# Where the sample tokens' cache fetch, the first gate products and one query conversion stand in a hybrid decoder step on 8 cores

## The edit

The list of steps is edited around head 0's pieces. The split step of two weight chunks, and the eviction of the first gate product, go behind the first two of head 0's pieces; the product itself stays where it was on TensorE ("ahead" issues it there). The samples' fetch becomes a step of its own behind the five pieces. The third gate product joins the second ahead of the turns, so that head 0's parts carry six gates and not seven, with none at part 5. The conversion of the second pair of query rows goes from part 5 to part 6 of head 0.

```diff
-    fill = {(h, part): [gates[2 + 7 * h + n]] for h in range(2) for n, part in enumerate((0, 1, 2, 3, 5, 6, 7))}
+    fill = {(h, part): [gates[3 + 6 * h + n]] for h, places in enumerate(((0, 1, 2, 3, 6, 7), (0, 1, 2, 3, 5, 6, 7)))
+            for n, part in enumerate(places)}
...
-    s += [("sample_tokens",), ("value", "b", 1, 8)] + gates[:1] + [("piece", 0, n) for n in range(len(DCHUNKS))]
-    s += [("exp", 0), ("recip", "b", 0)]
-    s += gates[1:2]
+    s += [("sample_tokens",), ("value", "b", 1, 8), ("ahead", gates[0]), ("piece", 0, 0), ("piece", 0, 1)]
+    s += [("splits_among_pieces",), gates[0]] + [("piece", 0, n) for n in range(2, len(DCHUNKS))]
+    s += [("sample_fetch",), ("exp", 0), ("recip", "b", 0)] + gates[1:3]
...
-                s += [("query_rows", 1)] if (h, part) == (0, len(DCHUNKS)) else []
+                s += [("query_rows", 1)] if (h, part) == (0, 6) else []
...
-        step = steps[place]
-        at.setdefault(("splits_before_keys",) if step == ("key", "a", 1, 0, 0) else step, []).append(n)
+        elsewhere = {("key", "a", 1, 0, 0): ("splits_before_keys",), ("ahead", ("gates", 0)): ("splits_among_pieces",)}
+        at.setdefault(elsewhere.get(steps[place], steps[place]), []).append(n)
...
             act.activation(s_own[:, :], ps[0:NB, 5, 0:NHA + 3 * HPG], ACT.Copy).then_inc(tok_ev, 1)
+
+        def act_sample_fetch(act):
             wait_rows_free(act)
             act.wait_ge(qn_out, 16)
             for b in range(NB):
...
+                elif kind == "sample_fetch":
+                    act_sample_fetch(act)
```

## The program it belongs to

```python
def layer_prompt(x, p, rel_bias):          # layer_sample is the same for 8 single tokens with caches
    x = half_ffn(x, ...)                                         # FFN 1
    h = rmsnorm(x, p['mix_pre_g'])
    qa, ka, va, logf, qb, kb, vb, ga, gb = in_projection(h, p['w_in'], p['b_f'])
    o_a = fox_prompt(qa, ka, va, logf)                           # branch a, 8 heads
    for g, (window, dil) in enumerate(DIL_PAIRS):                # branch b, 3 groups x 4 heads
        parts.append(dilated_prompt(qb[:, :, hs], kb[:, :, hs], vb[:, :, hs],
                                    group_bias(rel_bias, g, window, dil), window, dil))
    o_b = combine_groups(parts, x.dtype)
    x = merge_branches(x, o_a, o_b, ga, gb, ...)                 # (ga*(o_a@w_a) + gb*(o_b@w_b)) @ w_out
    x = half_ffn(x, ...)                                         # FFN 2

def dilated_core(q, kv_g, bias, valid):
    s = jnp.einsum('bqhd,bqjhd->bqhj', q, kv_g[:, :, :, 0]).astype(jnp.float32) + bias
    s = jnp.where(valid[None, :, None, :], s, NEG_INF)
    m = jnp.max(s, axis=-1)
    e = jnp.exp(s - m[..., None])
    ...
```

## Where the time went without the edit

| what | value |
|---|---|
| median of 3 runs (lowest to highest) | 1333.03 us (1332.63 to 1423.57) |
| the profiled execution's own time | 1331.28 us |
| its span (slowest core, core 2) | 1329.4 us |
| spans of the 8 cores | 1326.2 to 1329.4 us |
| busy: PE, PEld, DVE, ACT, POOL | 94%, 82%, 53%, 36%, 12% |

### One profiled run, no edit

How to read it: one execution, slowest core, us unless ns; L and a number is a source line. 1 busy time by engine, 2 the same in 40 slices (tenths; PEclk the granted TensorE clock), 3 DMA queues, 4 the chain that set the end, 5 groups by cost and what they waited for, 6 DMA issues and landing times. The chain is left out here.

```text
span 1329.4 us, 17531 instructions; the slowest of 8 cores (1326.2 to 1329.4 us)
## 1 busy us (share of the span) xinstructions
PE 1254.5 (94%) x6926; PEld 1083.6 (82%) x6926; DVE 706.4 (53%) x1091; ACT 482.0 (36%) x847; POOL 162.3 (12%) x210
## 2 busy tenths in 40 slices
PE   6999999999999999999999899899999688889996
PEld 6788777777788888888888787798989687789996
DVE  6645252524253434343446786746454584668873
ACT  5321111111111111111125775444433353567773
POOL 0130100101101012101000000100001541301100
PEclk9999999999999999999999999999999797799999
DMA  6121233333321513111122443312133865648982
GB/s 222 51 66 51 52 70 65 75 64 67 60 70 48 118 57 111 48 48 48 48 83 93 129 75 96 102 49 90 37 113 111 227 175 170 175 143 260 286 261 49
DMA packets 45644, 138.41 MB, mean 104 GB/s; under 512 B 10219, under 2 KB 13965, under 8 KB 44595
## 3 DMA queue, kind: packets, MB, share of 16 engines
q1 hardware_dynamic: 31856, 113.27, 28.2%
q0 software_dynamic: 9152, 20.03, 7.9%
q10 hardware_dynamic: 4556, 3.99, 1.6%
HBM read 130.17 MB, written 9.75 MB: 105 GB/s over the span
## 5 line engine op out<-in xcount | busy, mean ns | idle before, releaser
L692 PE MATMUL ps<-h,w_hi 128*128 128x512 f32 (+2 forms) x832 | 327.3, 393 | 3.3 <-DVE w_lo L639 2.3
L693 PE MATMUL ps<-h,w_hi 128*128 128x512 f32 (+2 forms) x832 | 326.1, 392 | 0.0
L639 DVE TENSOR_TENSOR w_lo<-w_raw,w_hi 128x1024 fp32r<-128x1024 f32 (+1 forms) x209 | 259.4, 1247 | 123.3 <-ACT w_hi L633 121.2
L694 PE MATMUL ps<-h,w_lo 128*128 128x512 f32 (+2 forms) x832 | 324.0, 389 | 0.0
L633 ACT ACTIVATE w_hi<-w_raw 128x1024 fp32r<-128x1024 f32 (+1 forms) x209 | 215.5, 1041 | 188.7 <-PE ps L694 159.2
L692 PEld LDWEIGHTS ps<-h,w_hi 128*128 128x128 f32 x832 | 157.4, 189 | 41.6 <-issue 3.9
L694 PEld LDWEIGHTS ps<-h,w_lo 128*128 128x128 f32 x832 | 157.9, 190 | 34.2
L693 PEld LDWEIGHTS ps<-h,w_hi 128*128 128x128 f32 x832 | 157.4, 189 | 33.5 <-issue 0.5
L692 PE MATMUL ps<-u_hi,w_hi 128*128 128x512 f32 x352 | 137.6, 391 | 1.5 <-DVE u_lo L1958 1.4
L693 PE MATMUL ps<-u_lo,w_hi 128*128 128x512 f32 x352 | 137.1, 390 | 0.0
L694 PE MATMUL ps<-u_hi,w_lo 128*128 128x512 f32 x352 | 137.0, 389 | 0.0
(11 more groups left out here) (342 smaller groups left out, 1953.4 us busy)
## 6 DMA issues: line engine op xcount, KB each, us to landing
w_raw<-w_chunks SPq DMA_DIRECT2D x201, 512.0 KB, 4.8
x_quarter<-x_t POOLq DMA_DIRECT2D x4, 1024.0 KB, 7.9
x_quarter<-x_t SPq DMA_DIRECT2D x3, 1024.0 KB, 15.4
bias_rows<-bias_row POOLq DMA_DIRECT2D x3, 1024.0 KB, 45.4
w_raw<-w_chunks SPq DMA_DIRECT2D x8, 384.0 KB, 5.2
bias<-bias_rows POOLq DMA_DIRECT2D x8, 256.0 KB, 5.9
cache_rows<-cache_b ACTq DMA_DIRECT2D x4, 384.0 KB, 4.6
bias<-bias_rows POOLq DMA_DIRECT2D x8, 160.0 KB, 6.1
```

The lines of the kernel that those rows point to most:

```text
L639: dve.tensor_tensor(lo_of[at][:, 0:w], raw_of[raw][:, 0:w], hi_of[at][:, 0:w].bitcast(F32), ALU.subtract).then_inc(w_lo_done, 1)
L692: pe.matmul(out, hi[:, n, :], r_hi, start=(first and n == 0), stop=False)
L693: pe.matmul(out, hi[:, n, :], r_lo, start=False, stop=False)
L694: last = pe.matmul(out, lo[:, n, :], r_hi, start=False, stop=(end and n == tiles - 1))
```

## Timing with the edit

The edit hardly moved the run time (-0.16%).

The changed kernel takes 1330.32 us (median of 20 runs, 1328.10 at the lowest) against 1333.08 us; the ratio is 0.9984, 95% interval 0.9977 to 0.9990, so 1.3 to 3.1 us less. The forecast was 6 us less.

The account below looks back on a forecast made before the run. The prediction took TensorE around 1030 us to be bound by a queue, not work: ScalarE's samples' fetch held VectorE from head 0's first piece. It summed 7 - 3 + 2 = 6 us, giving 1327 us, between 1321.5 and 1332.

Parts of the forecast that it names:

- The first piece of head 0 was to come 8.3 us earlier: Head 0's first piece on VectorE: starts when its bias tiles land, about 1032.3 instead of 1040.6, an estimated 8.3 us earlier.
- as forecast (4.3): Bias tiles for head 0's first two pieces: issued up to about 1028 us, taken to land in 4.3 us.
- charged 1 us: Two splits and gate eviction, some 2.7 us, between head 0's pieces: partly hidden under TensorE's work, so 1 us charged.
- some 7 us were to be left at the maximum: Maximum of head 0: about 7 us of gain left after the charge for splits and gate eviction.
- I take back 3 us: Head 1's first piece: bias tiles and spread query row still land about 1049 and 1053 us, so 3 us are lost.
- The forecast's own way to no gain: Earlier weight refills crowd the DMA engines; head 1's tiles and spread row land some 3 us later: about 1334 us.
- Some 2 us were to return at the next stall: Next stall: moving the third gate product and two query conversions of 1.12 us returns about 2 us.

## Looking back

### Why the forecast of 6 us missed

The main cause: taking ScalarE's stand in the samples' fetch out of the path (7.1 us on core 2: about 3.1 us of waiting for the queries' write and 3.9 us of issuing the transfers) brought the maximum of head 0's scores 6.3 us forward, but the DMA engines were already full there (busy share 0.94 to 1.01 from 1040 to 1050 us on core 2 before the change), so what VectorE needs next, a weight chunk and head 1's bias tiles, hardly came sooner. The first chunk that refills the ring was asked for some 3 us sooner and was in flight for 12.1 us in place of 10.5, so it landed only some 1.6 us sooner. VectorE stood 5.7 us for chunks and tiles (0.2 us before), and of the 6.3 us only 0.9 were left when it came to sum the first sample's products (the samples' reduction, one stage on). With 2.35 MB of transfers left out of the stretch those waits fell to 0.5 us and the kernel took 0.9927 of the time before (0.9908 to 0.9945), against 0.9984 (0.9977 to 0.9990) for the change and 0.9989 (0.9978 to 1.0000) for the kernel before without the same bytes.

Point by point, in means over the eight cores of one profiled execution, each core's times counted from the start of ScalarE's copy of the samples' queries (the query copy):

- The first piece of head 0 was to come 8.3 us earlier: it was 6.2 us (11.5 to 5.3 us after the query copy). The mechanism was right, and head 0's tiles took 4.1 us on the slowest core, as forecast (4.3). The estimate was taken from core 2, which had waited longest: the eight-core mean was 11.5 us and core 2's 12.9.
- The two splits and the gate eviction among the pieces were charged 1 us, and some 7 us were to be left at the maximum: 6.3 us were left, but partly by luck. With the fetch alone moved, and no split among the pieces, it was 4.0 us from the first piece to the maximum; with the change it was 5.9 us, so the splits and the eviction cost some 1.9 us and not 1. That this is no more than the 6.0 us of the kernel before is owed to something that the forecast did not reckon with, TensorE's clock: the granted clock between first piece and maximum was 0.57 (0.50 is the 1.2 GHz level) before the change, behind TensorE's stand of 9.8 us, and 0.96 with it, and the matmuls of the last three pieces took 4.6 us on core 2 before and 2.6 us on core 5 after. Putting the two splits ahead of the pieces instead gave the maximum 1.0 us sooner and no time (0.9979, 0.9967 to 0.9991).
- **"I take back 3 us", for head 1's tiles and the spread query row that land late, is the step that failed.** It was 5.4 us. It looked for the wait at these two transfers alone, at the times at which they had landed before. The transfer that came to matter first was the refill of the weight ring: 4.8 of the 5.7 us of waits were for a chunk, which was asked for sooner and took 14.5 us on the slowest core among all else that was in flight. The forecast's own way to no gain, in which the earlier refills crowd the DMA engines, had this crowd in it, but as a rival and not as a term of the sum, and it looked for the wait at the tiles and the spread row rather than at the chunk.
- Some 2 us were to return at the next stall: 2.9 us did, from the first sample's reduction to the second's (26.2 to 23.3 us). The third gate product's early place gives about 1.8 us of that (with it back among head 0's parts, 25.1 us); the query conversion was not tried by itself.
- The sum by what was measured, 6.3 - 5.4 + 2.9 = 3.8 us, agrees with the 4.0 us at the last head's maximum; the timed runs give 1.3 to 3.1 us. What separates the two stays open. The time is that of the slowest core; in 19 runs of the changed kernel the slowest and the fastest core lay 8.8 us apart on the mean, and in the runs of the kernel before 7.7 to 8.5 us on three chips, so a wider spread does not explain it.

So the forecast of 6 us falls to 3.8 us when its terms are put at what they measured, above all by the 2.4 us of the step that failed; no run here places the further 0.7 to 2.5 us between that and the timed gain. Of the four parts of the change only the fetch's place is seen in the time: with the fetch alone moved, the ratio to the kernel before was 0.9986 (0.9977 to 0.9995).

Moving 0.98 MB of tiles and 0.39 MB of spread rows to a later place shortened the waits here to 3.2 us and lengthened VectorE's waits for chunks in the next stage from 1.4 to 6.4 us; the ratio was 0.9999 (0.9989 to 1.0010). The bytes have to pass, and in this program the stage behind had no room for them either.

The Trainium skill, "DMA: Bandwidth & Descriptors", section "Issuing engines are not separate DMA queues", says that DMAs started by the scalar, sync or gpsimd engine run on the same 16 DMA engines and interleave. The trace agrees: on the slowest core of the changed kernel, tiles from GpSimd's queue (14.0 us, 4.1 us earlier on) and weight chunks from SyncE's (14.5 us, 3.6 us later on), asked for within the same 3.5 us, were slowed alike.

### What to carry to other kernels

When a wait is taken off the path, look at what else is asked for in the time that is won: where the DMA engines are as full as here (a busy share of 0.87 to 1.00), the engine may only reach the next landing sooner, and wait there. Price that landing at what is in flight, not at when it landed before, and do so for every transfer on the new path, the ring of weights too. Leaving bytes out and moving bytes are different tests: only the first showed the cause here, since the moved ones made the same wait one stage on. And when a stand of TensorE is taken away, look up the granted clock behind it: the clock can hide what the new order costs.

### What the runs showed of the hardware that was not expected

A weight split of VectorE takes 1.22 us, but under the samples' products on GpSimd (the cache rows times the spread query rows) it took up to 3.4 us. One such case, 2.75 us, in GpSimd's timeline, changed kernel, core 5:

```profile
1054.74 2.39 POOL L1314 TENSOR_TENSOR cache_rows<-cache_rows 128x1024 f32<-128x1024 f32 x1
```

VectorE's timeline there:

```profile
1055.47 2.75 DVE L640 TENSOR_TENSOR w_lo<-w_raw,w_hi 128x1024 fp32r<-128x1024 f32 x1 [0.56 <-ACT w_hi L634]
```

The split began 1.66 us before the product's end at 1057.13 and ended 1.09 us after it: as if it stood still until then. The Trainium skill, "SBUF — State Buffer", section "SBUF: two separate sides", says that a GpSimd operation that reads SBUF and a VectorE operation with two inputs in SBUF exclude each other for a whole instruction; these two rows agree. It is no cause of the outcome: the splits between maximum and reduction took 2.0 us longer than 1.22 us each on the mean before and 1.4 us with the change.

A chunk of 512 KB landed in 3.6 us on core 5 of the changed kernel when it was asked for at 1058 to 1060 us and in 14.5 us when asked for in the crowd at 1037 to 1040 us, a factor of four.
